# First gather behind the position counts, and layer 1's conv states on ScalarE's queue

## The edit

TensorE's slab turn moves ahead of the position counts, and the spread weights move behind the first gather. VectorE no longer sums the block counts, writes `nsubi` after the spread slots, and signals that the first expert may start before it waits for the gather. `gsh` and `xgt` move off the place of `cbt`, and ScalarE issues the load of layer 1's conv states after its squares.

```diff
-        gsh = arena[:, gs_start:gs_start + 2 * GW]
-        xgt = arena[:, gs_start - 2 * GW:gs_start]
+        gsh = arena[:, vmask_start:vmask_start + 2 * GW]
+        xgt = qflat[:, 0:2 * GW]
...
-                    if l > 0 and j == G_VG:
-                        sp.wait_ge(slab_step, 4 * l + 4)
-                        sp.dma_start(cbt[0:120, :, :], hist_v[l]).then_inc(cb_loaded, 16)
...
+                pe.wait_ge(V.mod2_evac, 4)
+                mod_turn(7, s1).then_inc(V.mod2_fold, 1)
+
                 pe.wait_ge(V.h2_copied, 3)
                 pe.wait_ge(V.m_ready, 1)
                 mm(ps[:, 2, 0:E], C("tri"), rt[:, 10, 0:E], True, True)
...
-                pe.wait_ge(V.mod2_evac, 4)
-                mod_turn(7, s1).then_inc(V.mod2_fold, 1)
-
                 pe.wait_ge(V.h2_copied, 5)
-                pe.wait_ge(V.route_ready, 1)
-                for k in range(2):
-                    mm(ps[:, 1 + 2 * k, 0:T], ones, wt_diag[:, k, :], True, True)
...
                 gather(BANK_A).then_inc(V.g0_done, 1)
+                pe.wait_ge(V.route_ready, 1)
+                for k in range(2):
+                    mm(ps[:, 1 + 2 * k, 0:T], ones, wt_diag[:, k, :], True, True)
                 pe.wait_ge(V.x0_copied, 1)
                 transposes(BANK_B, xtok).then_inc(V.g0_done, 1)
-                pe.wait_ge(V.route_ready, 3)
+                pe.wait_ge(V.route_ready, 2)
                 for k in range(2):
                     last = mm(ps[:, 2 * k, 0:T], ones, slot_diag[:, k, :], True, True)
                 last.then_inc(V.g0_done, 1)
+                pe.wait_ge(V.route_ready, 3)
...
-                act.wait_ge(V.route_ready, 2)
+                act.wait_ge(V.route_ready, 3)
...
+                if l < L - 1:
+                    act.wait_ge(V.last_comb, 2)
+                    act.dma_start(cbt[0:120, :, :], hist_v[l + 1]).then_inc(cb_loaded, 16)
...
-                v.tensor_scalar(nsubi[:, 0:E], nsubs, 1.0, None, ALU.add)
                 ch.link(v.tensor_scalar(nsubs, nsubs, 1.0, None, ALU.add))
-                ch.link(v.tensor_reduce(rt[:, 14, 2 * E:2 * E + 1], nsubs.unsqueeze(1), AX.X, ALU.add))
-                v.tensor_copy(nsubi[:, E:E + 1], rt[:, 14, 2 * E:2 * E + 1])
...
-                last.then_inc(V.route_ready, 1)
-                dve.wait_ge(V.route_ready, 2)
+                ch.link(last)
                 dve.wait_ge(V.mod2_fold, 3)
                 spread(slot_diag, slots).then_inc(V.route_ready, 1)
+                v.tensor_copy(nsubi[:, 0:E], nsubs).then_inc(V.route_ready, 1)
...
-                dve.wait_ge(V.route_ready, 2)
+                dve.wait_ge(V.route_ready, 3)
                 dve.sem_inc(routed, 1)
+                dve.sem_inc(V.hT_kept, 1)
                 dve.wait_ge(V.states_stored, 32)
                 dve.wait_ge(V.g0_done, 1)
                 dve.wait_ge(V.g0_done, 3)
-                dve.sem_inc(V.hT_kept, 1)
```

More of the change, by code:

```diff
@@ L308, in hybrid_step_kernel @@
         fin_rs, fin_y, fin_tr, fin_cd, fin_cp, y_out = V.rstd_ready, V.h_ready, V.h2_trans, V.x_mid, V.norm2_sq, V.Sa_stored
+        hist_v = state_conv.rearrange("l b t c -> l (b t) c").rearrange("l (r p) c -> l p r c", p=120)
         block = ctx.enter_context(nc.Block())
@@ L363, in _ @@
             conv_load(0, lambda s: 1)
-            hist_v = state_conv.rearrange("l b t c -> l (b t) c").rearrange("l (r p) c -> l p r c", p=120)
             sp.dma_start(cbt[0:120, :, :], hist_v[0]) \
```

## The computation

```python
for l in range(DEPTH):
    sh1, sc1, gt1, sh2, sc2, gt2 = split(silu(c) @ w_mod[l] + b_mod[l], 6)
    h = rms_norm(x, g_mix_norm[l]) * (1 + sc1) + sh1
    # w_in: q k v g (retention, 4 heads) and u z (depthwise conv, 31 taps, over conv_bufs[l])
    mix, s_new, buf_new = token_mixers(h, pos, ret_states[l], conv_bufs[l], ...)
    x = x + gt1 * (mix @ w_out[l])
    h = rms_norm(x, g_ffn_norm[l]) * (1 + sc2) + sh2
    # softmax over 16 experts; best group of 4; top 2 in it; each token goes to 2 experts
    ff = grouped_moe(h, w_router, b_router, w_exp_gate[l], w_exp_up[l], w_exp_down[l])
    x = x + gt2 * ff
return rms_norm(x, g_final), new_ret, new_conv
```

## The kernel as it stood

| what | value |
|---|---|
| span of the profiled execution; its own time | 1422.5 us; 1424.26 us |
| busy: TensorE, VectorE, ScalarE | 88%, 38%, 18% |
| bytes moved, mean rate | 502.33 MB, 353 GB/s |
| layer 0 routing: TensorE idle before the position counts | 215.88 to 220.34 us |
| same place: ScalarE's six copies, the slab's among them | 214.58 to 217.38 us |
| granted clock, 215-220, 220-225, 225-230 us | 0.91, 0.50, 0.91 |
| weight loads of SyncE's queue in layer 0: none issued | 220.8 to 241.46 us |
| layer turn: ScalarE's eight squares | 713.66 to 716.78 us |
| layer turn: ScalarE's square root of the norm | 719.94 us |
| conv states of layer 1: issue on SyncE's queue, landed | 732.16, 757.30 us |
| layer 1: four blocks of the input product | 733.13 to 750.58 us |
| from behind the conv states' transposes to the end of the output product, layer 0 | 52.40 to 202.54 us |
| the same, layer 1 | 759.00 to 909.46 us |
| DMA rate 711-733 us | 407 to 409 GB/s |

### Its profile

How to read it: one execution, slowest core, us unless ns; L and a number is a source line. 1 busy time by engine, 2 the same in 40 slices (tenths; PEclk the granted TensorE clock), 3 DMA queues, 4 the chain that set the end, 5 groups by cost and what they waited for, 6 DMA issues and landing times.

```text
span 1422.5 us, 35535 instructions
## 1 busy us (share of the span) xinstructions
PE 1246.2 (88%) x14594; PEld 764.0 (54%) x14595; DVE 543.3 (38%) x1345; ACT 257.1 (18%) x486; POOL 92.4 (6%) x142
## 2 busy tenths in 40 slices
PE   6999998976899799999688999889979799999866
PEld 3776655633355355555356766555535355555424
DVE  3597655211122122223037966652212122222213
ACT  2111322111111112111030123312111111211102
POOL 0081010000000000000001610100000000000000
PEclk9999999977799799999789999989989899999977
DMA  9953788999999997899997347879999999999994
GB/s 347 372 226 125 303 320 326 408 409 410 409 410 410 410 410 290 341 410 410 409 398 265 152 155 303 319 312 408 409 409 409 410 410 410 409 410 404 410 410 158
DMA packets 131552, 502.33 MB, mean 353 GB/s; under 512 B 8617, under 2 KB 8937, under 8 KB 131360
## 3 DMA queue, kind: packets, MB, share of 16 engines
q1 hardware_dynamic: 127790, 491.10, 87.5%
q0 software_dynamic: 3312, 10.23, 2.2%
q10 hardware_dynamic: 402, 0.33, 0.1%
HBM read 495.47 MB, written 7.00 MB: 353 GB/s over the span
## 4 chain that ended last, share of the span: by engine, by line
PE 48%; SPq 37%; DMA 7%; issue 4%; ACT 2%; DVE 2%; PEldq 0%; DVEq 0%; ACTq 0%; PEld 0%
PE ps L452 46%; SPq L406 32%; PE ps L455 2%; DMA arena<-in_state_conv 2%; ACT arena L907 2%; DMA ring<-in_w_mod 2%; DMA ring<-in_w_exp_up 1%; SPq L432 1%; DMA ring<-in_w_exp_down 1%; DMA arena<-in_w_exp_up 1%; SPq L361 1%; SPq L411 1%; SPq L379 1%; SPq L351 1%; DVE rt L1374 0%
## 5 line engine op out<-in xcount | busy, mean ns | idle before, releaser
L452 PE MATMUL ps<-ring,arena 128*32 128x256 f32 x6592 | 413.0, 400 | 56.5 <-DMA ring<-in_w_exp_up 21.6
L452 PEld LDWEIGHTS ps<-ring,arena 128*32 128x32 f32 x6592 | 213.2, 114 | 232.4 <-DMA ring<-in_w_exp_up 38.8
L907 ACT ACTIVATE arena<-ps 128x256 f32<-128x256 f32 (+3 forms) x306 | 122.9, 412 | 1032.4 <-PE ps L452 940.3
L452 PE MATMUL ps<-hT,ring 128*128 128x288 f32 x1024 | 256.7, 412 | 4.4 <-ACT hT L907 4.1
L452 PEld LDWEIGHTS ps<-hT,ring 128*128 128x128 f32 x1024 | 196.1, 193 | 63.9 <-issue 7.8
L452 PE MATMUL ps<-arena 128*32 128x256 f32 (+1 forms) x2448 | 168.6, 403 | 28.9 <-DMA arena<-in_w_exp_gate 16.4
L452 PEld LDWEIGHTS ps<-arena 128*32 128x32 f32 (+1 forms) x2448 | 88.3, 119 | 98.3 <-issue 29.3
L1520 DVE TENSOR_TENSOR arena<-ps,arena 128x256 f32<-128x256 f32 x52 | 22.1, 424 | 294.3 <-ACT arena L907 294.3
L1202 DVE SCALAR_TENSOR_TENSOR arena<-arena,wcT 128x256 f32<-128x256 f32 x240 | 123.5, 577 | 1.6
L455 PE MATMUL ps<-cst,arena 128*128 128x128 f32 (+5 forms) x352 | 68.2, 298 | 34.4 <-ACT arena L907 17.4
L1523 DVE TENSOR_TENSOR arena<-ps,arena 128x256 f32<-128x256 f32 x52 | 22.1, 425 | 194.0 <-PE ps L452 194.0
(11 more groups left out here) (193 smaller groups left out, 775.0 us busy)
## 6 DMA issues: line engine op xcount, KB each, us to landing
ring<-in_w_exp_up SPq DMA_DIRECT2D x88, 1024.0 KB, 18.2
ring<-in_w_exp_down SPq DMA_DIRECT2D x88, 1024.0 KB, 18.4
ring<-in_w_exp_gate SPq DMA_DIRECT2D x80, 1024.0 KB, 18.3
ring<-in_w_mod SPq DMA_DIRECT2D x48, 1024.0 KB, 12.3
arena<-in_w_exp_gate SPq DMA_DIRECT2D x48, 1024.0 KB, 18.2
ring<-in_w_in SPq DMA_DIRECT2D x24, 1024.0 KB, 22.4
arena<-in_w_exp_up SPq DMA_DIRECT2D x20, 1024.0 KB, 17.2
arena<-in_w_exp_down SPq DMA_DIRECT2D x20, 1024.0 KB, 18.3
```

Of the source, the lines that this page charges most:

```text
L452: return nc.tensor.matmul(out, lhsT, rhs, start=start, stop=stop, skip_group_check=True)
L907: return nc.scalar.activation(out, in_, f, **kw)
```

## Forecast, written ahead of the run

The prediction took TensorE's own order of work to set the time in both places. Gains of 5.6 us (conv states) and 3 us (routing tails) summed to 8.6 us, so 1413.8 us, between 1410.5 and 1417.

## Measured

The edit saved 0.68% of the run time.

The changed kernel took 1414.83 us (median of five runs, 1412.22 to 1416.5) against 1423.63 us for the kernel before beside it: 8.8 us less by the medians. The ratio over all runs is 0.9932 (95% interval 0.9913 to 0.9952), which is 9.7 us less (6.8 to 12.4).

The account below looks back on a forecast made before the run.

Parts of the forecast that it names:

- the conv states: Turn to layer 1: the earlier load removes TensorE's wait ahead of the transposes; a net gain of 5.6 us was kept.
- the routing tails: From position counts to first expert in both layers: slab turn moved into idle time, earlier gather; 1.5 us twice, 3 us.
- its two terms: Turn to layer 1: 6.77 us gained from the vanished wait, against 1.2 us lost as the load passes ahead of modulation weights.
- The cost of passing ahead of the modulation weights: Turn to layer 1: 0.49 MB ahead of the last modulation weights, at 409 GB/s, delays the input product by 1.2 us.
- The load starts some 15 us earlier: Turn to layer 1: issued after ScalarE's last squares at 716.8 instead of 732.16, the states land long before 750.6.
- 1.5 us a layer: Routing tail: gain taken between about 1 us at half clock and about 2.2 us if the slab turn keeps the clock up.
- the tail's gain reaches the end in full: Both layers: weight loads restart only as the first expert frees slots, so the tails' 3 us reaches the end.
- The rival: Turn to layer 1: issuing holds ScalarE 25 us, input product about 15 us late, time near 1428 us; slower had chance 0.03.

## Afterwards

### Why the prediction was right

**The time and its main cause.** Forecast were 1413.8 us and a gain of 8.6 us, 5.6 from the conv states and 3 from the routing tails; measured were 1414.83 us and 8.8 us (9.7 by the ratio). The main cause is that TensorE no longer waits 6.77 us for layer 1's conv states. With only that load and the slab buffers moved, and the old routing tail, the kernel ran 5.8 us faster (ratio 0.9959, 0.9942 to 0.9975), and the wait of 6.77 us was gone. With only the routing tail changed it ran 1.0 us faster (0.9993, 0.9984 to 1.0002) and still waited 7.1 us.

**The conv states: the sum of 5.6 us was right, but its two terms were both too small.** That their errors nearly cancelled is luck. The wait was priced at its length, 6.77 us, because the rest of the mixer behind it took 150.5 us in layer 1 and 150.1 us in layer 0, where nothing waits. It cost more. While TensorE stood still the granted clock fell to 1.2 GHz, so the eight transposes behind it took 1.86 us instead of 0.98 and the next 192 matmul records 48.12 us instead of 46.73, first in the kernel before, then in the changed one:

```profile
759.00 48.12 PE L452 MATMUL ps<-hT,ring 128*128 128x288 f32 x192
```

```profile
757.08 46.73 PE L449 MATMUL ps<-hT,ring 128*128 128x288 f32 x192
```

Layer 0 was a poor yardstick: its first 192 records took 46.73 us too, and its stretch of 150.1 us was longer elsewhere, for in the changed kernel the same stretch of layer 1 takes 148.6 us. These are windows of the kernel before, during the wait and just behind it (the number before the last two is the granted clock):

```profile
750.00:757.00 7.00, 0.58 (x3) 0.12 (x1) 6.54 (x17) 0.41 (x1) 0.00 (x0) 0.86 1.03 268
757.00:760.00 3.00, 2.65 (x11) 2.37 (x12) 3.00 (x8) 1.27 (x4) 0.00 (x0) 0.50 1.03 414
```

The change thus took away 6.77 + 0.88 + 1.39 = 9.0 us there. Less the 2.3 us of the next point that is 6.7 us, inside the interval of the 5.8 us measured with the load and the buffers moved alone (3.6 to 8.3).

**The cost of passing ahead of the modulation weights was mis-sized.** The early load delays the modulation weights, whose arrival starts the input product; 1.2 us was worked out from its 0.49 MB at 409 GB/s. Three profiled executions with the early load on ScalarE's queue started the input product 44.06 us (mean) after the first modulation load, three without it 41.74 us: 2.3 us, with a spread of 1.3 to 1.6 us within either three. The bytes alone do not account for it, as the total rate fell too while the states passed (the last number of these windows, of the changed kernel and then of the kernel before, is GB/s):

```profile
722.00:727.00 5.00, 2.52 (x23) 0.58 (x12) 2.46 (x5) 0.60 (x1) 0.00 (x0) 1.00 1.03 324
```

```profile
722.00:727.00 5.00, 4.24 (x41) 1.36 (x36) 1.85 (x5) 0.60 (x1) 0.00 (x0) 1.00 1.03 410
```

In the changed kernel's own profiled execution the delay was 2.7 us (44.70 against 42.04). The four blocks of the input product then started at half clock and took 1.07 us longer (18.52 against 17.45); that the early load causes this too is not shown, since with the new routing tail alone they took 18.27 us and with the conv states alone 17.45.

When ScalarE issued the same load only after it had shifted layer 1's input (added the modulation's shift to it), the modulation weights came as before the change, nothing waited for the states, and the kernel took 1412.38 us. In that order the cost at the turn is gone.

**"The load starts some 15 us earlier" was not the whole reason for the vanished wait.** Issued late on ScalarE's queue, at 734.6 us and 0.4 us before the input product, it still landed in 12.6 us, in time. On SyncE's queue, which was streaming weights, it needed 25.1 us. A queue of its own is enough. The earlier start might have been enough too: 717.3 us, as in the changed kernel, and 25.1 us make 742.4, before the transposes; that was not run. The Trainium skill, DMA: Bandwidth & Descriptors, section "Queues, rings and completion order", says that each DMA engine takes turns between the queues that have work, a packet at a time. The traces fit that: 9.2 and 12.6 us to landing on ScalarE's queue, while SyncE's had a backlog. The same skill's Trainium Kernel Development and Optimization, section "Key Constraints", says that issuing from several engines only saves issue time. The trace differs: the load landed 12.5 to 15.9 us faster, counted from its issue.

**The routing tail: 1.5 us a layer was about right in the traces, its cause partly.** TensorE was to do the slab turn in its idle time before the position counts and to gather right behind the one-hot rows; that came (0.15 us behind them instead of 2.96). The gain was put at about 2.2 us if the slab turn in the gap kept the clock up and at about 1 us if not, and 1.5 us was taken between the two. The clock did not stay up: it fell to 1.2 GHz in both layers, and the gather took 3.09 and 3.08 us. The order alone still paid. In the two executions with the old order the tail from the counts to the first expert took 9.79 to 11.11 us (mean 10.55), in the three with the new order and no filler 8.35 to 9.53 (mean 9.14): 1.4 us a layer. That this is near 1.5 and not 1 is partly luck: the forecast compared with a gather of 1.70 us, as in layer 0 of the kernel before, but in that kernel's layer 1 the old order's gather took 3.09 us as well. With filler products in the gap, whose results nothing reads, it took 7.70 and 7.27 us, and in layer 1, where the clock held, VectorE's spread slots came last. The Trainium skill, TensorE: Matmul & The Clock Gate, Part 1, says that the throttled clock is the default and that activity releases it. The traces agree as to the two levels, 0.50 and 1.00, but in layer 0 the clock fell in spite of the filler.

**That the tail's gain reaches the end in full is not shown.** The forecast let both tails' gains reach the end, because weight loads restart only as the first expert frees slots. With the new tail alone the kernel was 1.0 us faster where the two tails were 3.1 us shorter. The interval reaches 2.3 us, and part may be differences between executions; the cause stays open.

**The rival did not come.** It had the issue of the load hold ScalarE for 25 us and so delay its square root. ScalarE's issue took 0.59 us; its square root started at 719.37 us, before the change at 719.94.

### What to carry to other kernels

A small load that an engine needs soon is better not put into a queue that streams weights back to back: here it landed in 25 us there, and in 9 to 13 us on another engine's queue. Issue it just early enough: here it delayed the weights that it passed by about twice what its bytes suggest, so put it behind the last transfer that something waits for. A wait of TensorE can cost its length and then the slow clock behind it, here 2.3 us on top of 6.8.

### What was not expected of the hardware

Loading 0.49 MB in 240 rows of 2 KB on ScalarE's queue beside the backlog of SyncE's lowered the total rate from 410 to 324 GB/s for 5 us (336 GB/s in the kernel with the conv states alone; with the filler products, where the load was issued at 710.5 us, 363 to 364 GB/s from 711 to 722 us). The wait for one load slowed the matmuls behind it: 1.86 us for eight transposes that took 0.98 us without the wait. With six filler products of 128 by 256 in the gap the clock stayed up through one routing tail (1.00) and not through the other (0.51).
